# Two adaptive-modulation rows written to one 32-row strip of a PSUM bank instead of two

### What does this kernel compute?

```python
for i in range(DEPTH_2):
    ...
    shift, scale, gate = jnp.split(jax.nn.silu(c) @ ada_w[i] + ada_b[i], 3, axis=-1)
    h_lat = rms_norm_2(x, pre_norm[i]) * (1 + scale[:, None]) + shift[:, None]
    if need_ctx_in:
        shift_c, scale_c, gate_c = jnp.split(jax.nn.silu(c_ctx) @ ada_w[i] + ada_b[i], 3, axis=-1)
        h_ctx = rms_norm_2(ctx, pre_norm[i]) * (1 + scale_c) + shift_c
    ...
    x = x + gate[:, None] * rms_norm_2(y_lat, post_norm[i])
```

### Which lines change?

In `pe_ada` both matmuls of a pair now write strip 0 (rows 0 to 31) of bank 4; the row picked, 12 v + m, stays. The first of the pair has the start flag in blocks 0 and 12, the second the stop flag in blocks 11 and 19. In `pe_strips` strip 1 now also gets its start flag at the first unit. For turn 2 only 32 rows are copied and turned, with 24 columns of the identity in place of `strip_sum`.

```diff
@@ pe_strips
                 ins = pe.matmul(PB[4][32 * q:32 * q + 32, :], ZC[:, 2 * (w % 8) + k, 11 - m:43 - m], ARAW[:, w % 2, k, :],
-                                start=u == STRIP0 and q > 1, stop=False, skip_group_check=True)
+                                start=u == STRIP0 and q > 0, stop=False, skip_group_check=True)
@@ pe_ada
                 for v in range(2):
                     r = 12 * v + m
-                    ins = pe.matmul(PB[4][32 * v:32 * v + 32, :], PICK[:, 31 - r:63 - r], ACC[:, v, :], start=b in (0, 12),
-                                    stop=b in (11, 19), skip_group_check=True)
+                    ins = pe.matmul(PB[4][0:32, :], PICK[:, 31 - r:63 - r], ACC[:, v, :], start=b in (0, 12) and v == 0,
+                                    stop=b in (11, 19) and v == 1, skip_group_check=True)
             ins.then_inc(ada_summed, 1)
@@
-        ROW_COUNT = {0: 128, 1: 128, 2: 64}
+        ROW_COUNT = {0: 128, 1: 128, 2: 32}
@@ pe_rows
             rows_ = ROW_COUNT[turn]
-            pick = SUM4[0:rows_, :]
+            pick = SUM4[:, :] if turn < 2 else ident[0:rows_, 0:24]
```

### What does the profiler show before the change?

How to read it: one execution, slowest core, us unless ns; L and a number is a source line. 1 busy time by engine, 2 the same in 40 slices (tenths; PEclk the granted TensorE clock), 3 DMA queues, 4 the chain that set the end, 5 groups by cost and what they waited for, 6 DMA issues and landing times.

```text
span 1800.9 us, 25487 instructions
## 1 busy us (share of the span) xinstructions
PE 1711.9 (95%) x10020; PEld 1464.9 (81%) x10020; DVE 1281.5 (71%) x2051; ACT 789.6 (44%) x1247; POOL 7.3 (0%) x14
## 2 busy tenths in 40 slices
PE   6699999999999799999999999999899989999897
PEld 5688888989989698888888878889898977777676
DVE  5799968568656668786887788775885566666444
ACT  6333366635555543323332223325454454454343
POOL 0000000000000000000000000000000010000000
PEclk9799999999999999999999999999999999999999
DMA  8488865647676354354555547552352464444343
GB/s 309 155 267 278 264 195 184 206 138 251 205 285 214 129 178 140 117 169 135 187 187 187 187 143 231 187 188 71 127 178 87 126 223 129 135 129 141 105 161 121
DMA packets 167984, 317.31 MB, mean 176 GB/s; under 512 B 14636, under 2 KB 22968, under 8 KB 167352
## 3 DMA queue, kind: packets, MB, share of 16 engines
q1 hardware_dynamic: 161440, 307.80, 51.7%
q10 hardware_dynamic: 5720, 5.78, 1.0%
q0 software_dynamic: 704, 2.10, 0.4%
HBM read 313.54 MB, written 2.10 MB: 175 GB/s over the span
## 4 chain that ended last, share of the span: by engine, by line
PE 64%; DVE 8%; ACT 3%; issue 1%; DMA 1%; ACTq 0%; DVEq 0%; SPq 0%
PE bank L598 16%; PE bank L599 16%; PE bank L600 16%; DVE w_low L353 3%; PE bank L3177 2%; PE bank L3179 2%; PE bank L3178 2%; PE bank L2905 1%; PE bank L2538 1%; PE bank L2906 1%; PE bank L2925 1%; ACT w_high L343 1%; DVE big L784 1%; PE bank L506 1%; PE bank L2916 1%
## 5 line engine op out<-in xcount | busy, mean ns | idle before, releaser
L600 PE MATMUL bank<-operand,w_low 128*128 128x256 f32 (+2 forms) x2384 | 752.1, 315 | 0.0
L598 PE MATMUL bank<-operand,w_high 128*128 128x256 f32 (+2 forms) x1952 | 647.0, 331 | 50.7 <-DVE w_low L353 42.0
L599 PE MATMUL bank<-operand,w_high 128*128 128x256 f32 (+2 forms) x1952 | 632.5, 324 | 0.0
L343 ACT ACTIVATE w_high<-raw 128x1024 fp32r<-128x1024 f32 (+4 forms) x416 | 394.7, 981 | 421.4 <-PE bank L600 185.4
L353 DVE TENSOR_TENSOR w_low<-raw,w_high 128x1024 fp32r<-128x1024 f32 (+4 forms) x416 | 453.0, 1128 | 161.3 <-ACT w_high L343 158.7
L600 PEld LDWEIGHTS bank<-operand,w_low 128*128 128x128 f32 x2384 | 457.9, 192 | 27.9
L598 PEld LDWEIGHTS bank<-operand,w_high 128*128 128x128 f32 x1952 | 376.7, 193 | 97.6 <-issue 34.3
L599 PEld LDWEIGHTS bank<-operand,w_high 128*128 128x128 f32 x1952 | 377.2, 193 | 30.0 <-issue 2.4
L471 DVE SCALAR_TENSOR_TENSOR ada_acc<-ada_raw,silu_c,ada_acc 128x512 f32<-128x512 f32 x478 | 328.5, 747 | 9.8 <-DMA ada_raw<-in_ada_w 7.3
L596 PE MATMUL bank<-operand,w_high 128*128 128x512 f32 x432 | 150.8, 395 | 0.0
L598 PE MATMUL bank<-operand_small,w_high 128*128 128x512 f32 (+1 forms) x304 | 119.5, 393 | 7.1 <-DVE big L451 2.6
(11 more groups left out here) (400 smaller groups left out, 1707.3 us busy)
## 6 DMA issues: line engine op xcount, KB each, us to landing
ada_raw<-in_ada_w SPq DMA_DIRECT2D x192, 512.0 KB, 4.1
raw<-in_w_in SPq DMA_DIRECT2D x96, 512.0 KB, 5.1
raw<-in_pool_w_in SPq DMA_DIRECT2D x64, 512.0 KB, 5.4
raw<-in_mla_w_in SPq DMA_DIRECT2D x48, 512.0 KB, 4.4
raw<-in_w_out SPq DMA_DIRECT2D x32, 512.0 KB, 5.2
raw<-in_pool_w_out SPq DMA_DIRECT2D x32, 512.0 KB, 5.5
raw<-in_mla_w_out SPq DMA_DIRECT2D x32, 512.0 KB, 4.3
raw<-in_xa_wkv SPq DMA_DIRECT2D x16, 512.0 KB, 6.2
```

The costliest lines, as they stand in the source:

```text
L343: ins = nc.scalar.activation(view(HI[:, slot, ks, :], False), view(RAW[:, slot, ks, :], True), ACT.Copy)
L598: pe.matmul(out_, hi, x[:, 0, :], start=first, stop=False, skip_group_check=True)
L599: pe.matmul(out_, hi, x[:, 1, :], start=False, stop=False, skip_group_check=True)
L600: return pe.matmul(out_, lo, x[:, 0, :], start=False, stop=last, skip_group_check=True)
```

### What were the times without the change?

| | before |
|---|---|
| median of 3 runs | 1802.33 us (1800.77 to 1802.71) |
| the profiled execution, its own time | 1802.71 us |
| its span in the trace | 1800.9 us |
| TensorE (PE) busy | 1711.9 us, 95% |
| weight loads of TensorE (PEld) busy | 1464.9 us, 81% |
| VectorE (DVE) busy | 1281.5 us, 71% |
| ScalarE (ACT) busy | 789.6 us, 44% |
| mean granted clock of TensorE | 0.985 |
| share of TensorE in the chain that ended last | 64% |

### Did it help?

Change in run time: +0.89%.

| | before | after |
|---|---|---|
| median | 1802.52 us (1800.77 to 1805.08, 4 runs) | 1819.55 us (1816.54 to 1819.64, 4 runs) |
| ratio | | 1.0089, 95% interval 1.0069 to 1.0108 |
| profiled execution, its own time | 1802.71 us | 1819.37 us |
| its span | 1800.9 us | 1817.6 us |
| TensorE busy | 1711.9 us | 1728.6 us |

The account below looks back on a forecast made before the run. TensorE was taken to set the pace wherever a pair stands; 15 longer pairs add 12.8 us, less a few tenths swallowed by idle TensorE time, +12.5 us: 1814.8 us, range 1809.5 to 1817.5.

Parts of the forecast that it names:

- a pair grows by 0.85 us, since its two matmuls can only follow each other on one strip: Accumulator sums into bank 4: each matmul holds the array about 0.85 us, so a pair goes from about 1.0 to 1.85 us.
- the delay reaches the end nearly whole: TensorE sets the pace, VectorE has slack: of 12.8 us for 15 pairs, idle TensorE time swallows a few tenths, leaving +12.5 us.
- The rival by which nearly all pairs would be hidden: VectorE's and the loads' pace ends TensorE's waits; all but three pairs hidden, 1805 us; chance of within 0.2%: 0.06.
- that a longer pair costs its own length and nothing more: Accumulator sums on TensorE: 15 longer pairs add 12.8 us; the shorter eviction and turning matmuls add nothing.

### Why the direction was right and the size was not

The change was forecast as slower by 12.5 us, 1814.8 us, at most 1817.5; measured were 1819.55 against 1802.52, slower by 17.0 us (ratio 1.0089, 1.0069 to 1.0108).

**The main cause.** The two fp32 matmuls that sum the latent and the context accumulator of a block (a pair; there are fifteen) write 32 PSUM rows each; the trace shows each as 128*32, which is 32 of the array's 128 columns. Before, they wrote different strips and ran side by side: their four instructions started two by two and spanned 1.05 us. After, both write rows 0 to 31; the instructions start one by one, 0.43 to 0.45 us apart, and span 1.90 us. With one of the two left out altogether the other spanned 1.04 to 1.05 us and the kernel took 0.9998 to 1.0028 of before: the second matmul had been free, and the change made it pay. Where the second was put on strip 0 of another bank it still spanned 1.90 us, on strip 1 or 2 of the same bank 1.05: what costs is the shared strip, not the shared bank. The strip fixes both the array's columns and the PSUM partitions that are written, and these runs do not part the two. The Trainium skill, TensorE: Matmul & The Clock Gate, section Why this matters for your kernels, says that small matmuls whose outputs lie at different multiples of 32 PSUM partitions land in distinct column groups and run at the same time. The traces agree: 1.05 us for two strips, 1.04 to 1.05 us for one matmul alone. The Trainium skill, same page, section Measured speedup vs the span model, gives about 4 ns of span for each tile more. In the first pair of before the second strip's matmul started 6 ns behind the first, close to that figure.

**The step "a pair grows by 0.85 us, since its two matmuls can only follow each other on one strip".** Right, and nearly the right size: 0.88 us from the distance between two pairs, with six pairs' growth in it (337.09 to 342.35 us), 15 x 0.88 = 13.2 us against the 12.8 of the sum.

**The step "the delay reaches the end nearly whole".** The forecast held that TensorE sets the pace where the pairs stand, that VectorE has slack, and took 0.3 us off for idle time of TensorE that swallows some. The first two held: VectorE waited 52.9 us instead of 46.4 for eight of these sums. The 0.3 us were not swallowed: TensorE's two largest waits between 640 us and the last pair were 2.6 and 2.2 us before, 2.6 and 2.3 after. The rival by which nearly all pairs would be hidden falls by the same waits, and by two runs: with only the first four pairs on one strip the kernel took 1.0040 (1.0025 to 1.0054) of before, with only the other eleven 1.0050 (1.0033 to 1.0067).

**The step that failed: that a longer pair costs its own length and nothing more.** The sum was fifteen times the growth of a pair, 12.8 us. It put at nothing, without a reason, what a longer pair does to the speed of the matmuls behind it, and what the granted clock adds. Missing were:

- 2.3 us of slower tempo in the fp32r product whose matmuls stand around the first four pairs. That product took 353.3 ns from one weight tile to the next until the first pair; behind a pair that spans 1.05 us it took 346.7 ns, behind one of 1.90 us it stayed at 353.4. From the first pair to the first of the strip matmuls, which go to four strips at once, the stretch went from 144.92 to 150.78 us, of which four pairs explain 3.5. It comes with the long pairs and not with the execution: three kernels whose four early pairs were all long took 150.77 to 150.78 us for it, and three in which all four were short (in one of them a single matmul each) 144.89 to 144.92. The trace of before already showed the tempo step at the first pair; a look at the distances before and behind it would have told that a pair does more than take its own time.
- about 1.2 us, the rest of the 16.7, at dips of the granted clock: 66.3 us of the profiled execution at 1.2 GHz against 56.3. Laid over each other matmul by matmul, the two traces shift against each other by +0.7, -1.3, +1.6, -1.6 and +1.8 us at dips that differ. That term also moves from run to run. Of the 14 executions of before that were measured beside the experiments, those with a mean granted clock of 0.984 to 0.986 took 1799.4 to 1802.7 us, those with 0.979 to 0.982 took 1802.9 to 1807.3. Of the seven executions of the kernel after, those at 0.984 and 0.986 took 1816.5 and 1814.7 us, at 0.981 to 0.983 they took 1819.4 to 1822.1. At the same mean clock, 0.984 and 0.986, the change costs 14.6 and 15.3 us (one execution on a side each), which is 13.2 + 2.3 within a microsecond.

Put together, the forecast of 1814.8 us lacked 2.3 us of tempo, 1.2 at the dips of the clock, 0.4 in the size of fifteen pairs and the 0.3 taken off, which makes 1819.0; the last 0.5 us is the difference between the profiled executions, which these terms are read from, and the medians. The upper end of the range, 1817.5, had room for the tempo but for nothing beside it.

**What stays open.** Why the tempo of that product has two values. A short pair (1.05 us) brought the quick one in each of the five cases in which it came upon the slow one; a long pair (1.90 us) never did. A long pair that came upon the quick tempo left it so twice and ended it once. Whether the dips of the clock lie later or last longer because of the change, or by chance, can't be told from executions whose mean clock differs by up to 0.009 within one kernel.

### What carries over to other kernels?

Before moving a small matmul's output, look at which 32-row strip it shares with its neighbours in the stream: two matmuls on different strips cost as one (1.05 us here), on the same strip nearly as two (1.90 us), and another bank is no help. Leaving one out and seeing nothing happen is the cheap test of whether it was free. When a trace shows that a stream's tempo changes at the instruction that you mean to touch, give the range room for that, and for what the granted clock does from run to run.

### What did the runs show that was not expected?

- A stream of like matmuls ran at two steady tempos at full granted clock, 346.7 and 353.4 ns a weight tile (1.9% apart), and an interruption of 1.05 us moved it from the slow one to the quick one each time. A tempo held for up to some 130 us, and the two values were the same in all eight traces.
- With one matmul of each pair left out, neither the span (1.05 us) nor the time until the product went on (0.98 us) changed.
- The mean granted clock ranged from 0.979 to 0.988 between executions of the kernel before, and its time with it, from 1807.3 to 1797.8 us.
